# Prompt attention in a two-layer decoder step: masks added by TensorE, softmax read out of PSUM, two heads in flight

**Trace summary.** One profiled execution on the slowest core, in us unless ns is written; L12 is line 12 of the kernel. 1 busy time (PEld: TensorE's weight loads), 2 busy tenths in 40 slices (PEclk: granted clock), 3 DMA queues, 4 the chain that ended last, 5 costly groups with the idle time before them and its releaser, 6 DMA issues.

```text
span 3817.2 us, 61458 instructions
## 1 busy us (share of the span) xinstructions
PE 3443.2 (90%) x25493; PEld 3283.1 (86%) x25493; DVE 1991.0 (52%) x2527; ACT 1263.2 (33%) x1698; POOL 522.0 (14%) x569
## 2 busy tenths in 40 slices
PE   3768989999999789886589999999998899999997
PEld 3666989999999689875468899888888899999996
DVE  4342467764776554634633332343335677647764
ACT  3321244433333443311133333312223444333333
POOL 0000000000000000020013565426760000000000
PEclk7886799999999899966889999879998999999998
DMA  4851456656765545440036555556665577567753
GB/s 154 268 190 50 139 151 179 176 176 188 184 178 162 168 144 176 140 159 0 0 79 165 149 172 157 174 140 183 189 186 167 147 184 184 163 191 184 183 166 105
DMA packets 635569, 596.35 MB, mean 156 GB/s; under 512 B 20398, under 2 KB 579450, under 8 KB 634759
## 3 DMA queue, kind: packets, MB, share of 16 engines
q1 hardware_dynamic: 591279, 434.97, 39.6%
q0 software_dynamic: 44144, 159.33, 14.2%
HBM read 586.59 MB, written 25.08 MB: 160 GB/s over the span
## 4 chain that ended last, share of the span: by engine, by line
PE 52%; DVE 5%; ACT 1%; DMA 1%; issue 0%; DVEq 0%; POOL 0%; ACTq 0%; POOLq 0%
PE acc L680 8%; PE acc L681 8%; PE acc L682 8%; PE acc L1018 4%; PE acc L1077 4%; PE sc L1059 4%; PE acc L1020 3%; PE acc L1019 3%; PE tp L1010 3%; PE acc L1039 2%; DMA out<-stg 1%; PE tp L988 1%; PE sc L971 1%; PE sc L947 1%; PE sc L941 1%
## 5 line engine op out<-in xcount | busy, mean ns | idle before, releaser
L680 PE MATMUL acc<-xH,wH 128*128 128x264 f32 (+1 forms) x4480 | 1282.0, 286 | 96.1 <-DVE wL L1605 40.9
L1605 DVE TENSOR_TENSOR wL<-wraw,wH 128x1024 fp32r<-128x1024 f32 (+2 forms) x816 | 903.9, 1119 | 815.5 <-ACT wH L1264 810.0
L681 PE MATMUL acc<-xL,wH 128*128 128x264 f32 (+1 forms) x4480 | 1278.1, 285 | 0.0
L682 PE MATMUL acc<-xH,wL 128*128 128x264 f32 (+1 forms) x4480 | 1277.4, 285 | 0.0
L1264 ACT CAST wH<-wraw 128x1024 fp32r<-128x1024 f32 (+2 forms) x816 | 786.1, 965 | 1370.2 <-PE acc L682 1287.3
L680 PEld LDWEIGHTS acc<-xH,wH 128*128 128x128 f32 x4480 | 852.5, 190 | 99.8 <-issue 58.5
L681 PEld LDWEIGHTS acc<-xL,wH 128*128 128x128 f32 x4480 | 853.1, 190 | 0.0
L682 PEld LDWEIGHTS acc<-xH,wL 128*128 128x128 f32 x4480 | 850.5, 190 | 0.0
L1994 DVE TENSOR_TENSOR kTL<-tp,kTH 128x512 fp32r<-128x512 f32 x256 | 176.8, 691 | 554.4 <-ACT kTH L1430 553.9
L680 PE MATMUL acc<-hidH,wH 128*128 128x264 f32 x1408 | 399.3, 284 | 0.0
L682 PE MATMUL acc<-hidH,wL 128*128 128x264 f32 x1408 | 399.3, 284 | 0.0
(11 more groups left out here) (296 smaller groups left out, 3537.7 us busy)
## 6 DMA issues: line engine op xcount, KB each, us to landing
wraw<-in_w_gu SPq DMA_DIRECT2D x176, 1024.0 KB, 7.9
wraw<-in_w_down SPq DMA_DIRECT2D x64, 768.0 KB, 6.3
wraw<-in_w_down SPq DMA_DIRECT2D x64, 640.0 KB, 5.2
wraw<-in_w_out SPq DMA_DIRECT2D x32, 1024.0 KB, 7.7
wraw<-in_w_kv SPq DMA_DIRECT2D x24, 1024.0 KB, 6.7
wraw<-in_w_mem_kv SPq DMA_DIRECT2D x16, 1024.0 KB, 7.5
wraw<-in_w_in_a SPq DMA_DIRECT2D x16, 1024.0 KB, 8.3
ring<-in_cache_mem_kv SPq DMA_DIRECT2D x32, 512.0 KB
```

What stands on the lines that cost most here:

```text
L680: mmul(o, wh[:, k, m, :], high(kk), start=first, stop=False)
L681: mmul(o, wh[:, k, m, :], low(kk), start=False, stop=False)
L682: mm = mmul(o, wl[:, k, m, :], high(kk), start=False, stop=last)
L1605: v.tensor_tensor(lo, raw, hi.bitcast(F32), ALU.subtract).then_inc(s_split, 1)
```

**Timings so far.**

| what | number |
|---|---|
| runs | 3816.37 us (3812.7 to 3817.72) |
| profiled execution | 3818.98 us, span 3817.2 us, granted clock 0.918 |
| busy over the span | PE 3443.2 us (90%), DVE 1991.0 us (52%), ACT 1263.2 us (33%), POOL 522.0 us (14%) |
| 1760 to 1915 us (155 us, heads of layer 1) | PE 87.61 us busy, DVE 91.53 us, ACT 30.18 us, DMA share 0.00, granted clock 0.80 |
| 1915 to 1948 us (33 us, memory heads of layer 1) | PE 20.34 us busy, DVE 14.20 us, ACT 5.57 us, granted clock 0.60 |
| 300 to 337 us (37 us, memory heads of layer 0 within it) | PE 25.23 us busy, DVE 16.47 us, ACT 4.52 us, DMA share 0.00, granted clock 0.71 |
| 1948 to 2000 us (52 us, sample stage) | PE 50.85 us busy, granted clock 0.94 |
| exponential of one head (ACT) | 1.056 us for 1024 columns, 0.21 us for 30; 0.63 us for 512 |
| sum, product or subtraction over 1024 columns (DVE) | 1.22 us each; 0.42 us for the result's 256 columns |
| four transposes 128x128 in the sample stage (PE) | 0.60 us; 0.39 us for one matmul of 512 columns |

**Reference program.**

```python
SCALE = HEAD_DIM ** -0.5

def mem_attend(qm, mkv):
    s = jnp.einsum('bshd,bmhd->bhsm', qm.astype(F32), mkv[:, :, 0].astype(F32)) * MEM_SCALE
    p = jax.nn.softmax(s, axis=-1)
    o = jnp.einsum('bhsm,bmhd->bshd', p, mkv[:, :, 1].astype(F32))
    return o.reshape(qm.shape[0], qm.shape[1], MEM_W).astype(qm.dtype)

def cmp_attend(q, ckv, ends, qpos):
    s = jnp.einsum('bqhgd,bnhd->bqhgn', q.astype(F32), ckv[:, :, 0]) * SCALE
    vis = ends[None, :] <= qpos[:, None]
    s = jnp.where(vis[None, :, None, None, :], s, NEG)
    p = jax.nn.softmax(s, axis=-1) * jnp.any(vis, -1).astype(F32)[None, :, None, None, None]
    o = jnp.einsum('bqhgn,bnhd->bqhgd', p, ckv[:, :, 1])
    return o, p

def gathered_attend(q, kg, vg, kpos, qpos):
    s = jnp.einsum('...hgd,...hkd->...hgk', q.astype(F32), kg.astype(F32)) * SCALE
    vis = kpos[..., :, None, :] <= qpos[..., None, None, None]
    p = jax.nn.softmax(jnp.where(vis, s, NEG), axis=-1)
    return jnp.einsum('...hgk,...hkd->...hgd', p, vg.astype(F32))
...
            o_c, o_s, o_w = branches(q)
            z = (gates[..., 0:1] * o_c + gates[..., 1:2] * o_s + gates[..., 2:3] * o_w)
```

**Patch.** One function, `prompt_heads`, takes the place of the branch loop and of `prompt_memory` on each engine. Scores go to the four `acc` banks, two for each of two heads in flight. The causal mask and the mask of the compressed keys are added by a matmul with the identity into the same bank. The quarter of the causal scores that lies wholly in the future (first 128 queries, last 128 keys) isn't computed. VectorE takes the maximum from PSUM and scales it; ScalarE reads PSUM, takes the exponential with the row's maximum as bias, and gives the row sum as well, one instruction per softmax row group (six a head, two for a memory head). The gates are put into one table `G6` ahead of the loop. The 12 heads and the 4 memory heads of layer 1 are one sequence.

```diff
+PQ0, PQ1, PCMP, PCOLS = 0, 256, 768, 800
...
+    c["cvis"] = np.where(vis | ~vis.any(-1, keepdims=True), 0.0, -BIG).reshape(128, -1)
...
-        pT = creg[:, 5632:6912].rearrange("p (k q) -> p k q", k=5)
+        pT = (creg[:, 5632:6656], creg[:, 7424:8448])
...
-        probs = work[:, O4:O4 + 2 * PCOLS].rearrange("p (t n) -> p t n", t=2)
-        probsm = work[:, O4:O4 + 2 * PCOLS][:, 0:1024].rearrange("p (a t n) -> p a t n", a=2, t=2)
-        O5 = O4 + 2 * PCOLS
+        head_p = (work[:, O4:O4 + PCOLS], creg[:, 4608:4608 + PCOLS])
+        O5 = O4 + 1280
...
-            def prompt_memory():
-                def scores(h):
+            def prompt_heads(heads):
+
+                base = cnt.get("head", 0)
+                cnt["head"] = base + len(heads)
+                copied = {}
+                def scores(i):
+                    kind, h = heads[i]
+                    if i >= 2:
+                        pe.wait_ge(s_head_exps, base + i - 1)
+                    x, y = acc[:, 2 * (i % 2), :], acc[:, 2 * (i % 2) + 1, :]
+                    if kind == "mem":
+                        for qt in range(2):
+                            mm = mmul(x[:, qt * MEM:(qt + 1) * MEM], u[:, NH + h, qt * 128:(qt + 1) * 128], mkT[:, h, :], start=True, stop=True)
+                    else:
+                        kv = h // G
+                        tri = C("causal")[:, 0:128]
+                        for br in range(2):
+                            k = kvT[:, (br + 1) * 8 + kv, 0:SEQ]
+                            mmul(x[:, br * SEQ:(br + 1) * SEQ], u[:, h, 128:256], k, start=True, stop=False)
+                            mmul(x[:, br * SEQ + 128:(br + 1) * SEQ], ident, tri, start=False, stop=True)
+                            mmul(y[:, br * 128:(br + 1) * 128], u[:, h, 0:128], k[:, 0:128], start=True, stop=False)
+                            mmul(y[:, br * 128:(br + 1) * 128], ident, tri, start=False, stop=True)
+                        for qt in range(2):
+                            o = y[:, 256 + qt * 16:256 + qt * 16 + PCB]
+                            mmul(o, u[:, h, qt * 128:(qt + 1) * 128], cbuf[:, 60 + kv * PCB:60 + (kv + 1) * PCB], start=True, stop=False)
+                            mm = mmul(o, ident, C("cvis")[:, qt * PCB:(qt + 1) * PCB], start=False, stop=True)
+                    mm.then_inc(s_head_scores, 1)
+                def turned(i):
+                    kind, h = heads[i]
+                    pe.wait_ge(s_p_ready, up(cnt, "p_ready"))
+                    p = head_p[i % 2]
+                    b = tp_open()
+                    tiles = (0, 256, 128, 384) if kind == "mem" else (PQ0, PQ1, PQ0 + 128, PQ1 + SEQ)
+                    for j in range(4):
+                        mm = trans(tp[:, b, j * 128:(j + 1) * 128], p[:, tiles[j]:tiles[j] + 128], ident)
+                    mm.then_inc(s_tp_ready, 1)
+                    up(cnt, "tp_ready")
+                    if kind != "mem":
+                        b = tp_open()
+                        for br in range(2):
+                            trans(tp[:, b, br * 128:(br + 1) * 128], p[:, PQ1 + br * SEQ + 128:PQ1 + (br + 1) * SEQ], ident)
+                        for qt in range(2):
+                            mm = trans(tp[0:PCB, b, 256 + qt * 128:256 + (qt + 1) * 128], p[:, PCMP + qt * 16:PCMP + qt * 16 + PCB], ident)
+                        mm.then_inc(s_tp_ready, 1)
+                        up(cnt, "tp_ready")
+                    copied[i] = cnt["tp_ready"]
+                def values(i):
+                    kind, h = heads[i]
+                    pe.wait_ge(s_tp_free, copied[i])
                     b = sc_open()
-                    for qt in range(2):
-                        mm = mmul(sc[:, b, qt * MEM:(qt + 1) * MEM], u[:, NH + h, qt * 128:(qt + 1) * 128], mkT[:, h, :], start=True, stop=True)
+                    o, p = sc[:, b, 0:SEQ], pT[i % 2]
+                    if kind == "mem":
+                        for kt in range(2):
+                            mm = mmul(o, memv[:, kt, h * 128:(h + 1) * 128], p[:, kt * SEQ:(kt + 1) * SEQ], start=(kt == 0), stop=(kt == 1))
+                    else:
+                        kv = slice(h // G * 128, (h // G + 1) * 128)
+                        for br in range(2):
+                            mmul(o, vN[:, br, 0, kv], p[:, br * SEQ:(br + 1) * SEQ], start=(br == 0), stop=False)
+                            mmul(o[:, 128:256], vN[:, br, 1, kv], p[:, 512 + br * 128:512 + (br + 1) * 128], start=False, stop=False)
+                        mm = mmul(o, cvp[0:PCB, kv], p[0:PCB, 768:1024], start=False, stop=True)
                     mm.then_inc(s_sc_ready, 1)
                     up(cnt, "sc_ready")
                 scores(0)
-                for h in range(MH):
-                    if h + 1 < MH:
-                        scores(h + 1)
-                    pe.wait_ge(s_p_ready, up(cnt, "p_ready"))
-                    b = tp_open()
-                    for kt in range(2):
-                        for qt in range(2):
-                            mm = trans(tp[:, b, (kt * 2 + qt) * 128:][:, 0:128], probsm[:, h % 2, qt, kt * 128:(kt + 1) * 128], ident)
-                    mm.then_inc(s_tp_ready, 1)
-                    up(cnt, "tp_ready")
-                    tp_filled()
-                    b = sc_open()
-                    for kt in range(2):
-                        mm = mmul(sc[:, b, 0:SEQ], memv[:, kt, h * 128:(h + 1) * 128], pT[:, kt, :], start=(kt == 0), stop=(kt == 1))
-                    mm.then_inc(s_sc_ready, 1)
-                    up(cnt, "sc_ready")
+                scores(1)
+                for i in range(len(heads)):
+                    turned(i)
+                    if i + 2 < len(heads):
+                        scores(i + 2)
+                    if i:
+                        values(i - 1)
+                values(len(heads) - 1)
...
-            def scores3(h):
-                kv = h // G
-                for br in (1, 2):
-                    b = sc_open()
-                    for qt in range(2):
-                        mm = mmul(sc[:, b, qt * SEQ:(qt + 1) * SEQ], u[:, h, qt * 128:(qt + 1) * 128], kvT[:, br * 8 + kv, 0:SEQ], start=True, stop=True)
-                    mm.then_inc(s_sc_ready, 1)
-                    up(cnt, "sc_ready")
-                b = sc_open()
-                for qt in range(2):
-                    mm = mmul(sc[:, b, qt * 16:qt * 16 + PCB], u[:, h, qt * 128:(qt + 1) * 128], cbuf[:, 60 + kv * PCB:60 + (kv + 1) * PCB], start=True, stop=True)
-                mm.then_inc(s_sc_ready, 1)
-                up(cnt, "sc_ready")
             pe.wait_ge(s_q_turned, up(cnt, "q_turned"))
-            scores3(0)
-            for h in range(NH):
-                kv = h // G
-                pe.wait_ge(s_p_ready, up(cnt, "p_ready"))
-                for g2 in range(3):
-                    b = tp_open()
-                    for kt in range(2 * g2, min(2 * g2 + 2, 5)):
-                        for qt in range(2):
-                            mm = trans(tp[:, b, ((kt % 2) * 2 + qt) * 128:][:, 0:128], probs[:, qt, kt * 128:(kt + 1) * 128], ident)
-                    mm.then_inc(s_tp_ready, 1)
-                    up(cnt, "tp_ready")
-                if h + 1 < NH:
-                    scores3(h + 1)
-                tp_filled()
-                b = sc_open()
-                for kt in range(5):
-                    v = vN[:, kt // 2, kt % 2, kv * 128:(kv + 1) * 128] if kt < 4 else cvp[:, kv * 128:(kv + 1) * 128]
-                    mm = mmul(sc[:, b, 0:SEQ], v, pT[:, kt, :], start=(kt == 0), stop=(kt == 4))
-                mm.then_inc(s_sc_ready, 1)
-                up(cnt, "sc_ready")
-
-            prompt_memory()
+            prompt_heads([("nsa", h) for h in range(NH)] + [("mem", h) for h in range(MH)])
...
-            def prompt_memory():
-                def exps(h):
-                    act.wait_ge(s_logits, up(cnt, "logits"))
-                    nc.scalar.activation(probsm[:, h % 2], probsm[:, h % 2], ACT.Exp, scale=SCALE).then_inc(s_exps, 1)
-                    up(cnt, "exps")
+            def prompt_heads(heads):
+
+                base = cnt.get("head", 0)
+                cnt["head"] = base + len(heads)
+                def exps(i):
+                    act.wait_ge(s_head_max, base + i + 1)
+                    x, y, p = acc[:, 2 * (i % 2), :], acc[:, 2 * (i % 2) + 1, :], head_p[i % 2]
+                    shift, total = st[:, i % 2, 6:12], st[:, 2 + i % 2, 0:6]
+                    if heads[i][0] == "mem":
+                        for qt in range(2):
+                            cols = slice(qt * MEM, (qt + 1) * MEM)
+                            ins = nc.scalar.activation(p[:, cols], x[:, cols], ACT.Exp, bias=shift[:, qt:qt + 1], scale=SCALE, accum_out=total[:, qt:qt + 1])
+                    else:
+                        for br in range(2):
+                            cols = slice(br * 128, (br + 1) * 128)
```

(181 more changed lines are left out.)

**Effect.** The edit saved 3.0% of the run time.

The changed kernel takes 3699.4 us, the median of 9 runs (3683.39 to 3719.45), against 3816.33 us in 10 runs (3810.76 to 3820.16) of the kernel before: a ratio of 0.9699 with a 95% interval of 0.9671 to 0.9727, 117 us less. The profiled execution took 3692.91 us, with a span of 3691.1 us and a granted clock of 0.931.

A forecast was written before the change was run, and what follows sets the result against it. The prediction took latency around the head loop as the bound, then PE with two heads in flight. Heads 75 us, memory heads 25 us and memsets 1 us made about 100 us: 3718 us, 8 in 10 within 3697 to 3743 us.

The forecast's parts named there:

- What bounded the heads: Layer 1's prompt heads: latency of a one-head chain, PE 57% and DVE 59% busy; with two in flight, PE bounds.
- The work taken from VectorE: Prompt heads: mask additions, subtractions and sums leave VectorE, some 3.7 us a head left; ScalarE rises to an estimated 4 us.
- A head of layer 1: Layer 1's 12 prompt heads: each falls from 13.69 to 7.4 us, 6.3 us less, 75 us in all.
- the prices of single instructions: PE in a head, at clock 0.80: 256 columns 0.25 to 0.29 us, 15 columns 0.155 us, a transposed tile 0.25 us.
- Memory heads: Eight memory heads: each falls from 6.87 to about 3.4 us, 25 us in all less the pipeline's filling.
- the memsets: Memsets of VectorE: 1 us more of gain.
- The strongest way to the other side: Long matrix products: lost idle time lowers the mean grant 3% from 0.918, PE grows 103 us, kernel 3820 us; slower: 0.02.

**Why the prediction was right, and what in it was off.**

**What bounded the heads, and what the change does to them: right.** The prediction said that no engine was full in the prompt's heads, that a chain through the engines set the time, and that with two heads in flight PE would bound the loop. The trace and the runs show it. The main cause of the 117 us is the overlap of two heads: with everything of the change in place but one head in flight, the stretch from the bias matmuls to the sample stage took 180.6 us, with two in flight 107.1 us, and before the change it took 218.5 us. With one head in flight VectorE waited 6.2 us in every head for its scores. That PE bounds the loop now was shown by leaving its mask matmuls out: the head fell from 6.05 to 5.15 us. The margin is small, as 1.3 us of PE's work went and 0.9 us came back, with PE then waiting for VectorE's weights. Leaving out the quarter of the scores that lies in the future, with the smaller things that came with it, is worth 27.5 us: with the old softmax and one head in flight the stretch took 191.0 us against 218.5. The Trainium skill, Perfetto Trace Analysis, section Roofline, says that a kernel with both matmul and memory use low is bound by latency; in this stretch PE was busy for 87.15 of 162.82 us and the DMA share was 0.00, and the trace agrees.

**The work taken from VectorE: a small part, to which the prediction gave no share.** The prediction put its removal beside the overlap and left VectorE 3.7 us of work a head and ScalarE 4 us, so that neither would bound. They had less: 29.33 and 29.23 us in nine heads, 3.3 us a head each. With VectorE's old masks, subtraction and sums and two heads in flight, the stretch took 125.0 us, so the new softmax is worth 17.9 us of the 111.4. With one head in flight the old softmax took 191.0 us and the new one 180.6 us, so there it is worth 10.4 us. The kernel with the old softmax took 3711.94 us and the changed one on the same chip 3721.85 us, so no run shows that this part of the change pays in the end. ScalarE's exponentials of a head went from 1.3 us (1.056 and 0.21) to 2.2 us (six of them, each with a read of its sum), and the masks cost PE 1.3 us of work a head.

**A head of layer 1: the gain was sized too low.** The prediction took 7.4 us, between 9.1 us at the granted clock of 0.80 and 6.4 us at 0.94; how the second was worked out it doesn't say. A head took 6.05 us, so at 7.64 us each the gain of 12 heads is some 92 us where 75 us were foretold. The clock wasn't something between: in nine heads it was 1.00, with PE busy for 54.46 of 54.46 us. But that is the smaller part of the miss. By the rule of three, 9.1 us at 0.80 are 7.3 us at 1.00, about what the prediction took, so 1.2 of the 1.35 us lie in the prices of single instructions. They were read as prices at 0.80, the mean of the stretch. The windows of those rows in the kernel before show three different grants (us, then PE, PEld, DVE, ACT and POOL busy, granted clock, DMA share, GB/s):

```profile
1814.08:1816.35 2.27, 2.27 (x10) 2.05 (x11) 0.00 (x0) 0.85 (x2) 0.00 (x0) 0.50 0.00 0
1816.35:1818.67 2.32, 2.32 (x9) 1.65 (x8) 0.69 (x1) 0.62 (x2) 0.00 (x0) 0.81 0.00 0
...
1819.63:1821.60 1.97, 1.97 (x9) 1.76 (x10) 1.87 (x4) 0.00 (x0) 0.00 (x0) 1.00 0.00 0
```

The first window has the transposes, so their 0.25 us is the price at half clock; in the changed kernel the eight of them took 0.93 us (1756.21 to 1757.14) and not 2.0. The 0.20 us for an instruction of 128 columns came from no row: twelve of them were put at 2.4 us and took 1.3 us, 0.11 us each from start to start. Eight of 15 columns were put at 1.25 us and took 0.8 us, and the four of 256 columns in the scores at 1.1 us and took 0.9 us, 0.22 us each. The values were put at 2.4 us and took 2.1 us.

The Trainium skill, TensorE: Matmul & The Clock Gate, section What's actually happening, puts the clock so: "the default state is throttled, and activity releases the throttle". In the head loop the trace agrees: with one head in flight and the same PE instructions, PE was busy for 73.01 of 102.73 us and the grant was 0.80, a mean over stretches at 1.2 and at 2.4 GHz. So the gaps of PE between the steps of the chain cost twice, an estimated 29.7 us as idle time and 18.6 us as slower work in nine heads. Other stretches don't agree, and there the measurement decides: in a stretch of matmuls of 1 and 60 columns ahead of the heads the grant was 0.50 while the profile shows PE busy for 27.20 of 27.20 us in the kernel before and for 27.00 of 27.00 us in the changed one:

```profile
1682.80:1710.00 27.20, 27.20 (x129) 27.20 (x128) 0.16 (x1) 0.66 (x2) 12.35 (x14) 0.50 0.67 234
```

**Memory heads: right in the period, the sum 4 us low.** The prediction had a memory head fall from 6.87 to 3.4 us and the eight of them give 25 us. The head took 3.39 us. Layer 0 gave 15.6 us and layer 1 13.5 us (1915.0 to 1946.7 before, 1793.0 to 1811.2 after), 29 us in all.

**Left out of the sum, and luck.** Some 5 us came in the sample memory scores behind the memory heads of layer 0, whose code is the same: 36.4 us at a granted clock of 0.54 before, 31.1 us at 0.64 after. Time times clock is 20 us in both, so the clock explains the difference; that it comes from PE entering them out of a stretch at 1.00 (the memory heads, 0.58 before) is likely and not tested. The 1 us foretold for the memsets no run sets apart. And 9.8 us were lost in the values of the sample stage: the same instructions took 450.1 us at a clock of 0.91 before, 459.8 us at 0.89 after, and 479.9 us at 0.85 in a second profile of the changed kernel. Time times clock is 408 to 410 us in all three, so the clock explains this difference too. The forecast of some 100 us less compares with 117 us by the medians (3816.33 and 3699.4 us), 126 us in the first profiled pair, and 96 us by the medians on a second chip (3817.65 less 3721.85). The measured median lies only 2.4 us above the lower end of the stated range, 3697 us. That it lies inside is in part luck: terms that were sized too low were made up for by time lost in a stage that the prediction had left out.

**The strongest way to the other side: a fall of the clock behind the heads is there, but neither its size nor its reason as the prediction had them.** It said that the idle time removed had kept the clock up in the long matrix products, and that the mean grant would fall by 3%, which costs 103 us. The granted clock of the whole kernel rose, from 0.918 to 0.931, and from the end of the sample stage's values to the end of the kernel it stayed (924.4 us before, 924.6 us after, 0.97 both). What fell was the clock in the sample stage's values, which cost 10 to 30 us. Why it fell there is open. A pause of 19 us before the sample stage, in which PE does nothing, left the values at 453.5 us and the kernel at 3709.92 us, with an interval that overlaps with that of the changed kernel (ratios 0.9711 and 0.9735), so it is not shown that idle time gives the clock back. With one head in flight, and PE idle in the heads as before, the values took 457 us, 7 us more than before the change. That speaks against idle time as the reason, but it is one profile each, and the two profiles of the changed kernel differ by 20 us. The prediction held this way unlikely because "the grant is lowest where PE idles"; that premise doesn't hold for the whole kernel, as the stretch at 0.50 with PE busy throughout shows. The spread of the times changed as well. In each variant with the new softmax the runs lay 16 to 37 us apart, with the old one 3 us (two heads in flight) and 10 us (one), and 8 to 11 us in the kernel before. Most variants have four runs, so that is a hint and no more, and no run says why.

**What to carry to other kernels.**

Where no engine is busy for more than some 60% of a loop and nothing is transferred, try a second iteration in flight before making the steps cheaper: here that was worth 66 to 74 us of 111, and the cheaper softmax 10 to 18. Size the new loop by the engine that will then be full. For TensorE take each price from rows whose own granted clock you have looked at, not from the mean of the stretch: here the mean was 0.80 and the rows stood at 0.50, 0.81 and 1.00, and the loop without gaps was granted 1.00. Then look at the stages behind: a saving of 18 us in one stage can't be seen in the time while a later stage varies by 30 us.

**What the runs showed of the hardware that was not expected.**

- The granted clock can fall to half in a stretch in which the profile shows no idle PE. In the second profile of the changed kernel it was 0.69, 0.50 and 0.60 in three windows of 50 us behind the start of the sample stage's values, after 0.99 over the 492.8 us before them. Over half of PE's instructions there are 1 or 3 columns wide, but so are many of those further on that were granted 1.00, so the width alone doesn't explain it. The kernel before fell there too, to 0.69, 0.80 and 0.86. The time lost differs from run to run: the kernel before lay within 15 us in all its runs (3810.76 to 3825.33), the changed one between 3683.39 and 3727.62 us.
- A ScalarE exponential with a row sum comes as two rows, the function and a read of the accumulator: 0.47 us and 0.20 us for 256 columns from PSUM, and even for 15 columns 0.29 us and 0.22 us. They overlap in part: two such pairs of 15 columns start 0.25 us apart.
- An instruction of 15 columns takes PE the same 0.11 us, start to start, as one of 128 columns, so a mask matmul of 15 columns weighs as much as one of 128.
